# A hybrid decoder step on eight cores: the whole FFN with weight tiles stationary, weights fetched in rows of 4096 bytes

## The chip, the cores and the metric

One Trainium2 chip, the same program on all 8 of its cores (two dies of four). The metric is the device time of the slowest core in microseconds. Before the change three runs gave 322.12, 318.28 and 322.24 us, median 322.12. On each core TensorE multiplies (PE; its weight loads are PEld), VectorE is DVE, ScalarE is ACT, GpSimd is POOL and SyncE is SP, which here issues nearly all transfers. All arithmetic of this stage is fp32.

## The reference

One layer of a decoder step for 512 prompt tokens and 8 samples of 4 new tokens with the same weights: RMS norm, one combined projection, two attention branches (a forgetting attention over a paged cache, and a dilated window attention), a gated merge, an output projection with residual, and the FFN that this change touches:

```python
h = x + m @ w_out
u = rmsnorm(h, norm2_g)
return h + (jax.nn.silu(u @ w_gate) * (u @ w_up)) @ w_down
```

The model width is 1024, the FFN has 2816 columns. w_gate, w_up and w_down are 1024 x 2816, 1024 x 2816 and 2816 x 1024 fp32 numbers, 34.6 MB together.

## The kernel before, in words

Every core takes 64 of the 512 prompt tokens and one sample, 68 tokens in all, and runs the whole layer for them, so every core reads all weights. Features stand on the 128 partitions and tokens in the columns (KT = 8 tiles of 128 features). Keys and values of the prompt are computed by every core for all tokens.

**Weights.** They lie in DRAM as units of 128 partitions x 2048 fp32 numbers, 1 MB each, one row of 8192 bytes for each partition: 20 units for the projection (`win`), 4 `wo`, 4 `wx`, 33 for the FFN (`ff`). SP issues one transfer per unit, in the order in which TensorE uses them, into one of 16 places in SBUF (`FF_PLACES` for the FFN). In front of each it waits until the unit that lay in the place has been used (`wait_unit_used`), so that in the FFN it is at most 16 units ahead. TensorE waits for each unit's landing (`wait_unit`).

**The FFN.** After the merge (`branch_product`, `merged_tile`) VectorE makes `hT` (the residual), `uT = hT * g2` and the sums of squares, TensorE and ScalarE make 1/rms (`rstd`). The gate and up products have two forms. In the first (`step_products`, 16 units, two steps of 2 x 512 columns) the tokens are stationary and the weights move: for each feature tile `rows_p` has 64 prompt tokens stationary and 512 weight columns moving, `rows_s` the last 32 token columns and 256 weight columns. The result has tokens on the partitions; the norm is applied behind the product, and `hidden_turned` transposes the product of silu and up back. In the second (`narrow_products`, the last 6 blocks of 128 columns) weight tiles are stationary: `narrow` splits each 128 x 128 tile into two halves of 64 columns, with the 68 tokens moving, and takes the normed input `uN`. The down product (`down`, 11 units) is of this second form throughout. A list by hand (`MIX`) interleaves the three kinds of units on TensorE and in the transfers.

Each fp32 matmul of the code shows as two MATMUL and two LDWEIGHTS records in the trace, so a unit used by `narrow`, 32 matmuls, is 64 pairs of records; L947 is the line of `narrow`, L996 that of `rows_p`, L1002 that of `rows_s`, L400 the transfer of a unit.

Of the kernel before, what the change touches and what calls it, by code (L numbers as in the profile page):

```python
# [61 lines left out]
STEPS = ((512, 0), (512, 8))  # L62
# [25 lines left out]
def program(nc, x, late, win, wo, wx, ff, par, cst1, cst2, csel, cpage, pages, table, ltable, dk, dv, sk, sv,  # L88
# [4 lines left out]
    with ctx:  # L93
# [67 lines left out]
        f_p, f_s = at_("ffn_rows", CA + 1856, [512]), at_("ffn_rows_smp", CA + 2368, [256])  # L161
# [79 lines left out]
        rstds = at_("rstd2", SA, [2 + OW])  # L241
        rstd2, rstdT = rstds[:, 0:2], rstds[:, 2:2 + OW]
        y_T = at_("y_by_feature", SA + 528, [2, KT // 2 * OW])
        fN = [at_(f"ffn_narrow{i}", SA + 1080 + 72 * i, [OW]) for i in range(2)]
        hTsq, hTsum = at_("h_T_squared", SA + 1224, [KT, OW]), at_("h_T_square_sums", SA + 1768, [OW])
        uN = at_("normed_whole", CA, [KT, OW])
# [7 lines left out]

        def pair_of(j):

            return bank[j % 2][:, 0:2 * OW]
# [27 lines left out]
        f_ps, sg_ok, hid_ok, hidt_ps, hidt_ok = sem("ffn_in_psum"), sem("ffn_sigmoid_ready"), sem("hidden_rows_ready"), sem("hidden_T_in_psum"), sem("hidden_ready")  # L285
        hTq_ok, uN_ok, ng_ok, nh_ok = sem("residual_T_squares"), sem("normed_whole_ready"), sem("narrow_sigmoid_ready"), sem("narrow_hidden_ready")
# [56 lines left out]
        def wait_unit_used(eng, n):  # L343
# [3 lines left out]
            elif U_OF[GB] <= n < U_OF[GB] + 4:  # L347
                eng.wait_ge(main_ps, job_no[("g", 1, n - U_OF[GB])] + 1)
            elif n < U_WO:
                wait_block_used(eng, max(b for b in range(8) if U_OF[b] <= n))  # L350
            elif n < U_WX:
                eng.wait_ge(mo_ps, n - U_WO + 1)
            elif n < U_FF:
                eng.wait_ge(h_ps, 2)
            elif MIX[n - U_FF][0] == "d":
                eng.wait_ge(du_ps, MIX[n - U_FF][1] + 1)
            else:
                eng.wait_ge(f_ps, F_DONE[n - U_FF])


        def p_columns(a):
            return a.rearrange("p (c h t) -> p c h t", h=2, t=OWN)

        def p_tiles(a, n):
            return a.rearrange("p (h c) t -> p c h t", h=2, c=n // 2)[:, :, :, 0:OWN]

        def s_columns(a, groups):
            return a.rearrange("p (i j r) -> p i j r", i=2, j=4)[:, :, 0:groups, 32 - DS:32]

        def s_tiles(a, n):  # L370
            return a.rearrange("p (j i) t -> p i j t", i=2, j=n // 2)[:, :, :, OWN:OW]
# [4 lines left out]
        def _(sp):  # L376
            def unit(n):
# [139 lines left out]
        def _(act):  # L517
# [160 lines left out]
            nc.scalar.activation(rstds, bank[6][:, 0:2 + OW], ACT.Ln, bias=eps).then_inc(hln_ok, 1)  # L678
            act.wait_ge(hln_ok, 1)
            nc.scalar.activation(rstds, rstds, ACT.Exp, scale=-0.5).then_inc(hrs_ok, 1)  # L680
            act.wait_ge(hrs_ok, 1)

            def step_sigmoid(s):
                w, base = STEPS[s]
                gate, smp = (2, 5)[s], (4, 7)[s]
                act.wait_ge(f_ps, F_DONE[U_OF_FF["t", s, KT - 1] - U_FF])
                if s:
                    act.wait_ge(hidt_ps, 2 * s)
                nc.scalar.activation(f_p[:, 0:w], bank[gate][:, 0:w], ACT.Sigmoid, scale=rstd2[:, 0:1]).then_inc(sg_ok, 1)
                nc.scalar.activation(f_s, bank[smp][:, 0:256], ACT.Sigmoid, scale=rstd2[:, 1:2]).then_inc(sg_ok, 1)  # L690

            def step_hidden(s):
                w, base = STEPS[s]
                n = 2 * w // 128
                act.wait_ge(hidt_ps, 2 * s + 1)
                nc.scalar.copy(p_tiles(hid[:, base:base + n], n), p_columns(bank[2][:, 0:w])).then_inc(hidt_ok, 1)
                act.wait_ge(hidt_ps, 2 * s + 2)
                nc.scalar.copy(s_tiles(hid[:, base:base + n], n), s_columns(bank[(3, 0)[s]][:, 0:256], n // 2)).then_inc(hidt_ok, 1)

            def narrow_sigmoid(j):  # L700
                act.wait_ge(f_ps, F_DONE[U_OF_FF["n", j] - U_FF])
# [3 lines left out]
            narrow_sigmoid(0)  # L705
            narrow_sigmoid(1)
# [831 lines left out]
```

## Time and profile before

| | |
|---|---|
| time, median of 3 runs | 322.12 us (318.28 to 322.24) |
| the profiled execution | 323.06 us, span 321.0 us on core 6, the slowest (315.3 to 321.0 us over the cores) |
| TensorE | busy 293.2 us (91%), 3903 MATMUL and 3903 LDWEIGHTS records |
| VectorE, ScalarE, GpSimd | 100.7 us, 116.7 us, 26.0 us |
| traffic | 80.69 MB, mean 251 GB/s |
| chain that ended last | TensorE 86%, VectorE 6%, issue 4%, DMA 3% |

The span runs from the first to the last instruction of the slowest core; the time of the same execution is 2.06 us more. "Busy" counts pipelined matmuls by modelled ends, so it does not say that TensorE is at its peak. In the chain "issue" is time in which an engine waited for nothing that the profile shows.

### The profile page before, as it was taken

The page shows a single profiled execution, that of the slowest core. Times are in us where ns is not written, and L with a number is a line of the kernel's source. Part 1 is how long each engine was busy: PE and PEld are TensorE (multiplying, and loading weights), DVE is VectorE, ACT ScalarE, POOL GpSimd, SP SyncE. Part 2 cuts the span into 40 slices and gives each one's busy share as a digit, 9 for nine tenths or more (in the row PEclk, how much of TensorE's full clock was granted, in tenths as well). Part 3 has the DMA queues.
Part 4 walks back from the last instruction along what each step waited for, and adds up shares of the span by engine and source line. Part 5 has one row for each costly group of instructions (what it writes and reads, how often), then busy time and mean ns, then how long its engine had stood idle before and what let it go on. Part 6 is the DMA issues. An engine that isn't in the chain of part 4 may idle for free.

```text
span 321.0 us, 8503 instructions; the slowest of 8 cores (315.3 to 321.0 us)
## 1 busy us (share of the span) xinstructions
PE 293.2 (91%) x3903; PEld 220.6 (69%) x3903; DVE 100.7 (31%) x182; ACT 116.7 (36%) x179; POOL 26.0 (8%) x39
## 2 busy tenths in 40 slices
PE   0499999999999999899995999967799999999996
PEld 0289979888889699586873466866435556646896
DVE  0796210740016657297010562120400030000201
ACT  3665668783142656684212463300021011000200
POOL 3134010181120100000000000000000000000000
PEclk9999899988999999898998699997988888888999
DMA  7999926399258998299429999999999999999201
GB/s 151 315 349 329 353 77 241 101 300 278 117 156 262 273 171 165 71 301 310 180 80 282 333 336 345 317 335 340 342 337 341 313 334 338 340 341 350 106 4 39
DMA packets 14022, 80.69 MB, mean 251 GB/s; under 512 B 2790, under 2 KB 3238, under 8 KB 5986
## 3 DMA queue, kind: packets, MB, share of 16 engines
q1 hardware_dynamic: 12338, 75.53, 74.4%
q0 software_dynamic: 1216, 4.23, 4.3%
q8 instruction: 31, 0.51, 0.7%
q10 hardware_dynamic: 432, 0.38, 0.5%
q14 instruction: 5, 0.04, 0.0%
HBM read 79.29 MB, written 5.02 MB: 263 GB/s over the span
## 4 chain that ended last, share of the span: by engine, by line
PE 86%; DVE 6%; issue 4%; DMA 3%; ACT 1%; SPq 0%; DVEq 0%; ACTq 0%
PE psum L947 24%; PE psum L1020 12%; PE psum L996 10%; PE psum L1052 7%; PE psum L1177 7%; PE psum L1002 5%; PE psum L966 3%; DMA x_whole<-x 3%; PE psum L989 3%; DVE x_rest L740 3%; PE psum L1282 1%; DVE w_rest L730 1%; PE psum L1205 1%; PE psum L1272 1%; PE psum L1189 1%
## 5 line engine op out<-in xcount | busy, mean ns | idle before, releaser
L996 PE MATMUL psum<-unit_place,normed 128*64 128x512 f32 x128 | 34.4, 687 | 0.6 <-DVE normed L906 0.6
L947 PEld LDWEIGHTS psum<-x_own_normed,unit_place 128*64 128x64 f32 x768 | 23.7, 138 | 6.1 <-issue 5.6
L947 PE MATMUL psum<-x_own_normed,unit_place 128*64 128x68 f32 x768 | 24.8, 225 | 3.3 <-issue 3.3
L947 PEld LDWEIGHTS psum<-hidden,unit_place 128*64 128x64 f32 x704 | 22.5, 144 | 0.7 <-issue 0.7
L947 PE MATMUL psum<-hidden,unit_place 128*64 128x68 f32 x704 | 23.0, 230 | 0.0
L730 DVE TENSOR_TENSOR w_rest<-unit_place,w_rounded 128x2048 fp32r<-128x2048 f32 x8 | 18.1, 2285 | 13.1 <-ACT w_rounded L528 8.3
L996 PEld LDWEIGHTS psum<-unit_place,normed 128*64 128x64 f32 x128 | 9.8, 154 | 17.5 <-issue 17.4
L1020 PE MATMUL psum<-x_rounded,w_rounded 128*128 128x258 f32 x128 | 19.2, 307 | 1.5 <-ACT w_rounded L528 1.5
L1020 PEld LDWEIGHTS psum<-x_rounded,w_rounded 128*128 128x128 f32 x128 | 17.5, 207 | 3.0 <-ACT w_rounded L528 2.6
L1002 PE MATMUL psum<-unit_place,normed 128*32 128x256 f32 x256 | 18.1, 431 | 0.0
L1020 PE MATMUL psum<-x_rest,w_rounded 128*128 128x258 f32 x128 | 17.4, 288 | 0.0
L1020 PE MATMUL psum<-x_rounded,w_rest 128*128 128x258 f32 x128 | 17.3, 286 | 0.1
L1002 PEld LDWEIGHTS psum<-unit_place,normed 128*32 128x32 f32 x256 | 8.2, 120 | 13.2 <-issue 7.8
L1020 PEld LDWEIGHTS psum<-x_rest,w_rounded 128*128 128x128 f32 x128 | 16.5, 196 | 0.0
L1020 PEld LDWEIGHTS psum<-x_rounded,w_rest 128*128 128x128 f32 x128 | 16.2, 192 | 0.4 <-DVE w_rest L730 0.4
L947 PEld LDWEIGHTS psum<-normed_whole,unit_place 128*64 128x64 f32 x384 | 13.9, 156 | 2.7 <-issue 2.7
L528 ACT CAST w_rounded<-unit_place 128x2048 fp32r<-128x2048 f32 x8 | 15.0, 1897 | 1.1 <-DMA unit_place<-win 1.1
L866 DVE CUSTOM_DVE_ANT_0 probs<-psum,consts_masks 128x512 f32<-128x512 f32 x8 | 5.5, 692 | 31.1 <-PE psum L968 28.4
L606 ACT ACTIVATE values<-psum,x_rstd_by_token 128x512 f32<-128x512 f32 x8 | 5.5, 688 | 26.9 <-PE psum L1177 21.2
L947 PE MATMUL psum<-normed_whole,unit_place 128*64 128x68 f32 x384 | 14.8, 245 | 0.0
L926 DVE TENSOR_TENSOR ffn_narrow<-psum,ffn_narrow 128x68 f32<-128x68 f32 x6 | 1.4, 227 | 42.7 <-ACT ffn_narrow L704 42.7
L947 PE MATMUL psum<-merged,unit_place 128*64 128x68 f32 x256 | 9.9, 246 | 5.2 <-issue 5.2
(261 smaller groups left out, 444.1 us busy)
## 6 DMA issues: line engine op xcount, KB each, us to landing
unit_place<-ff SPq DMA_DIRECT2D x33, 1024.0 KB, 19.7
unit_place<-win SPq DMA_DIRECT2D x20, 1024.0 KB, 12.0
unit_place<-wo SPq DMA_DIRECT2D x4, 1024.0 KB, 15.3
unit_place<-wx SPq DMA_DIRECT2D x4, 1024.0 KB, 19.8
x_whole<-x SPq DMA_DIRECT2D x4, 516.0 KB, 11.0
win_k<-sk SPq DMA_DIRECT2D x1, 2040.0 KB, 23.3
win_v<-sv SPq DMA_DIRECT2D x1, 2040.0 KB, 31.1
dsw_sample_keys<-dk SPq DMA_DIRECT2D x1, 1280.0 KB, 7.7
```

Source lines behind the costliest of these rows:

```text
L528: nc.scalar.copy(wh[:, q % 2], ring_raw[place_of(n)]).then_inc(wh_ok, 1)
L606: nc.scalar.activation(vr[:, br, t], bank[b], ACT.Copy, scale=rxT[:, t:t + 1]).then_inc(main_used, 1)
L730: V.tensor_tensor(ring_rest[s], ring_raw[s], wh[:, q % 2].bitcast(f32), ALU.subtract).then_inc(wl_ok, 1)
L740: V.scalar_tensor_tensor(xl[:, k], xs[:, k], g1[:, k:k + 1], xh[:, k].bitcast(f32), ALU.mult, ALU.subtract).then_inc(xl_ok, 1)
L947: i = mm(out[g:g + 64], w_[:, g:g + 64], x_, start=start, stop=stop, **kw)
L966: i = mm(score_bank(n), QB[:, n], kT[:, n, 0:TP], start=True, stop=(n >= NP))
L989: i = mm(bank[4 + hf][:, 0:n], headw, sq[r % 2][:, hf * HN:hf * HN + n], start=True, stop=True)
L996: i = mm(out[64 * h:64 * h + 64, 0:n], x_[:, 0:OWN], w_[:, n * h:n * h + n], start=first, stop=last)
L1002: i = mm(out[32 * j:32 * j + 32, 0:256], x_[:, S0:OW], w_[:, 256 * j:256 * j + 256], start=first, stop=last, skip_group_check=True)
L1020: i = mm(bank[bank_of(j) + hf][:, 0:HN], w_part((KF, KDW)[br], k)[a][:, m * 128:m * 128 + 128], xpart[e][:, k, hf * HN:hf * HN + HN], star ...
L1052: i = mm(bank[bank_of(j + t)], xpart[e][:, k, t * 128:t * 128 + 128], w_part((VF, VDW)[br], k)[a], start=(h + a + e == 0 and k == 0), stop ...
L1177: i = mm(bank[b], xpart[e][:, k, t * 128:t * 128 + 128], w_part(blk[br], k)[a], start=(n == 0 and k == 0), stop=(n == 2 and k == KT - 1))
```

## The change

All 22 blocks of 128 FFN columns now take the second form: `ffn_products(j)` multiplies one block of gate and one of up, weight tiles stationary, from one unit. The input is `uT`, without the norm. Behind the product VectorE multiplies gate and up of the block (128 x 136, from PSUM) by 1/rms (`gate_and_up_scaled`), ScalarE takes the sigmoid of the gate, VectorE makes two more products into `hidden`. Four PSUM banks go round, so block j waits for the scaling of block j-4. The down product follows whole after the last block. `step_products`, `narrow_products`, `hidden_turned`, the transposes, `uN` and `MIX` are gone. Order and number of the units (22 + 11 = 33) and the 16 places are as they were.

All weight units, those of the projection, the merge and the output included, are laid out in DRAM as two halves of 128 rows x 4096 bytes, and one transfer per unit reads both.

```diff
-T_, N_, D_ = (lambda s, p: [("t", s, p), ("t", s, p + 1)]), (lambda j: [("n", j)]), (lambda i: [("d", i)])
-MIX = (T_(0, 0) + T_(0, 2) + N_(0) + T_(0, 4) + N_(1) + T_(0, 6) + N_(2) + T_(1, 0) + N_(3) + T_(1, 2) + N_(4) + D_(0) + T_(1, 4) + N_(5) + D_(1) +
-       T_(1, 6) + [("d", i) for i in range(2, MF // 2)])
-U_OF_FF = {m: U_FF + i for i, m in enumerate(MIX)}
-F_DONE = [len([m for m in MIX[0:i + 1] if m[0] != "d"]) for i in range(len(MIX))]
-NN, ND_ = 6, MF // 2
-D_TILES = [0, 2, 4, 6, 16, 18, 20, 8, 10, 12, 14]
-N_UNITS = U_FF + len(MIX)
+U_DN = U_FF + MF
+N_UNITS = U_DN + MF // 2
 UNIT = 2048
 
 
...
                     src = wo[n - U_WO]
                 elif n < U_FF:
                     src = wx[n - U_WX]
+                elif n < U_DN:
+                    src = ff[n - U_FF]
                 else:
-                    src = ff[n - U_FF]
-                sp.dma_start(unit_2d[s], src).then_inc(w_in[s], 16)
+                    src = dn[n - U_DN]
+                sp.dma_start(unit_2d[s].rearrange("p (h c) -> p h c", h=2), src.rearrange("h p c -> p h c")).then_inc(w_in[s], 16)
...
+            nc.scalar.activation(rstdT, rstdT, ACT.Exp, scale=-0.5).then_inc(hrs_ok, 1)
+            for j in range(MF):
+                act.wait_ge(gn_ok, j + 1)
                 if j >= 2:
                     act.wait_ge(nh_ok, j - 1)
-                nc.scalar.activation(fN[j % 2], pair_of(j)[:, 0:OW], ACT.Sigmoid).then_inc(ng_ok, 1)
...
+                nc.scalar.activation(sN[j % 2], gN[j % 2][:, 0], ACT.Sigmoid).then_inc(ng_ok, 1)
             act.wait_ge(ya_ok, 1)
             act.dma_start(y[:, 0:4 * OW], y_T[:, 0]).then_inc(stored, 16)
...
+            for j in range(MF + 1):
+                if j < MF:
+                    dve.wait_ge(f_ps, j + 1)
+                    if j >= 2:
+                        dve.wait_ge(nh_ok, j - 1)
+                    V.tensor_tensor(gN[j % 2], ffn_bank(j)[:, 0:2 * OW].rearrange("p (a n) -> p a n", a=2),
+                                    rstdT.rearrange("p (a n) -> p a n", a=1).to_broadcast([128, 2, OW]), ALU.mult).then_inc(gn_ok, 1)
+                if j:
+                    i = j - 1
+                    dve.wait_ge(ng_ok, i + 1)
+                    dve.wait_ge(gn_ok, i + 1)
+                    step.done(V.tensor_tensor(sN[i % 2], gN[i % 2][:, 0], sN[i % 2], ALU.mult))
                     step.wait()
-                    V.scalar_tensor_tensor(f, u_, r, f, ALU.mult, ALU.mult).then_inc(hid_ok, 1)
-
-            def narrow_hidden(j):
-                dve.wait_ge(ng_ok, j + 1)
-                step.done(V.tensor_tensor(fN[j % 2], pair_of(j)[:, 0:OW], fN[j % 2], ALU.mult))
-                step.wait()
-                V.tensor_tensor(hid[:, 16 + j], pair_of(j)[:, OW:2 * OW], fN[j % 2], ALU.mult).then_inc(nh_ok, 1)
...
+            def ffn_products(j, k_tiles):
+
+                n = U_FF + j
                 wait_unit(pe, n)
+                for g in range(2):
+                    for k in k_tiles:
+                        at = 256 * k + 128 * g
+                        if j + g == 0:
+                            pe.wait_ge(un_ok, 1 + k // 4)
+                        i = narrow(ffn_bank(j)[:, OW * g:OW * g + OW], unit_2d[place_of(n)][:, at:at + 128], uT[:, k], start=(k == 0), stop=(k == KT - 1))
+                return i
+            for j in range(MF):
+                if j >= 4:
+                    pe.wait_ge(gn_ok, j - 3)
+                ffn_products(j, range(KT)).then_inc(f_ps, 1)
...
+            for p in range(0, MF, 2):
+                n = U_DN + p // 2
                 wait_unit(pe, n)
...
+                pe.wait_ge(nh_ok, p + 2)
...
+    half_rows = lambda w: c_(w.reshape(-1, 128, 2, UNIT // 2).transpose(0, 2, 1, 3))
```

TensorE from the last unit of the output projection into the FFN, before (`merged` and `normed` are the inputs of the two stages; a row with x32 is one unit of weights taken by `narrow`, and its 32 matmuls are 64 pairs of records):

```order
L947 MATMUL psum<-merged,unit_place_106 64x68 x32
L996 MATMUL psum<-unit_place_115,normed 64x512 x4
L996 MATMUL psum<-unit_place_116,normed 64x512 x4
L1002 MATMUL psum<-unit_place_115,normed 32x256 x8
L1002 MATMUL psum<-unit_place_116,normed 32x256 x8
L1370 MATMUL psum<-consts_first,h_T_square_sums 64x1 x2
L1372 MATMUL psum<-consts_first,h_T_square_sums 32x1 x4
L1373 MATMUL psum<-h_T_square_sums,consts_first 128x68
L996 MATMUL psum<-unit_place_109,normed 64x512 x4
L996 MATMUL psum<-unit_place_110,normed 64x512 x4
L1002 MATMUL psum<-unit_place_109,normed 32x256 x8
L1002 MATMUL psum<-unit_place_110,normed 32x256 x8
```

and with the change:

```order
L890 MATMUL psum<-merged,unit_place_104 64x68 x32
L890 MATMUL psum<-normed,unit_place_113 64x68 x32
L1264 MATMUL psum<-h_T_square_sums,consts_first 128x68
L890 MATMUL psum<-normed,unit_place_114 64x68 x32
L890 MATMUL psum<-normed,unit_place_107 64x68 x32
L890 MATMUL psum<-normed,unit_place_108 64x68 x32
```

In place of four rows that hold 8 to 16 matmuls per unit, each unit from the first on is one row of 32 matmuls; the line of `narrow` is now L890, and the row of the mean is L1264.

The end of the FFN on TensorE, before (the last step and the first of the down units behind it; `ffn_rows` are transposed there):

```order
L996 MATMUL psum<-unit_place_114,normed 64x512 x4
L1002 MATMUL psum<-unit_place_113,normed 32x256 x8
L1002 MATMUL psum<-unit_place_114,normed 32x256 x8
L947 MATMUL psum<-hidden,unit_place_101 64x68 x32
L947 MATMUL psum<-hidden,unit_place_102 64x68 x32
L1319 MATMUL psum<-consts_first,ffn_rows 128x128 x4
L1319 MATMUL psum<-consts_first,ffn_rows_smp 128x128 x2
L947 MATMUL psum<-hidden,unit_place_107 64x68 x32
L947 MATMUL psum<-hidden,unit_place_108 64x68 x32
```

and with the change, where the last gate and up blocks go over into the down product:

```order
L890 MATMUL psum<-normed,unit_place_109 64x68 x32
L890 MATMUL psum<-normed,unit_place_110 64x68 x32
L890 MATMUL psum<-hidden,unit_place_111 64x68 x32
L890 MATMUL psum<-hidden,unit_place_112 64x68 x32
L890 MATMUL psum<-hidden,unit_place_99 64x68 x32
```

Here too the wide products and the transposes went, and rows of 32 matmuls follow on each other without anything between.

## Rows read from the trace of the kernel before

**Rows 1.** The page: engines, then granted clock and DMA in 40 slices of the span.
```profile
PE 293.2 (91%) x3903; PEld 220.6 (69%) x3903; DVE 100.7 (31%) x182; ACT 116.7 (36%) x179; POOL 26.0 (8%) x39
...
PEclk9999899988999999898998699997988888888999
DMA  7999926399258998299429999999999999999201
```

**Rows 2.** Chain of waits in the FFN stage and the end: start, us, what.
```profile
227.89 3.65 PE psum L996 x16
...
240.83 2.39 PE psum L947 x64
...
304.10 13.99 PE psum L947 x448
318.11 0.44 DVE y_by_feature L938
```

**Rows 3.** Windows by stage: busy us of each engine (count), PEclk, DMA share, GB/s.
```profile
220.00:228.00 8.00, 5.52 (x132) 5.26 (x130) 1.14 (x3) 0.00 (x0) 0.00 (x0) 0.84 0.99 341
241.00:268.00 27.00, 27.00 (x342) 13.89 (x338) 3.66 (x10) 3.02 (x6) 0.00 (x0) 0.81 0.99 326
304.00:318.00 14.00, 14.00 (x449) 13.89 (x448) 0.44 (x1) 0.59 (x2) 0.00 (x0) 0.95 0.02 5
```

**Rows 4.** Tile view of the weight places: when their transfers are issued, unit of 1 MB.
```profile
L400 SPq DMA_DIRECT2D unit_place<-ff x33: 327/328/678, 175.2 to 279.5; - x33
```

**Rows 5.** DMA view of 293:304 us: GB/s in 40 slices of 0.275 us.
```profile
GB/s 357 328 238 387 417 358 328 298 387 447 179 447 477 387 268 477 417 387 477 298 298 179 149 60 30 30 30 0 0 0 60 0 0 0 0 0 0 0 0 0
```

**Rows 6.** The page, DMA queues: packets, MB, share of 16 engines.
```profile
q8 instruction: 31, 0.51, 0.7%
```

**Rows 7.** TensorE in order of time, merge stage, core 6: [idle before <- releaser].
```profile
211.12 1.34 PE L947 MATMUL psum<-attended,unit_place 128*64 128x68 f32 x37 [0.85 <-issue]
212.24 2.83 PE L947 MATMUL psum<-merged,unit_place 128*64 128x68 f32 x89
218.37 5.64 PE L947 MATMUL psum<-merged,unit_place 128*64 128x68 f32 x127 [3.31 <-issue]
225.88 1.40 PE L947 MATMUL psum<-merged,unit_place 128*64 128x68 f32 x40 [1.88 <-issue]
```

**Rows 8.** The same, core 3.
```profile
219.08 6.76 PE L947 MATMUL psum<-merged,unit_place 128*64 128x68 f32 x127 [3.31 <-issue]
226.93 1.29 PE L947 MATMUL psum<-merged,unit_place 128*64 128x68 f32 x36 [1.09 <-issue]
```

**Rows 9.** DMA queues in 218.4:223.2 us, nothing on q8.
```profile
q1 hardware_dynamic: 215, 1.58, 96.9%
```

**Rows 10.** DMA queues in 223.2:224.6 us.
```profile
q8 instruction: 1, 0.02, 5.7%
```

**Rows 11.** DMA queues in 173.7:178.6 us, nothing on q8.
```profile
q1 hardware_dynamic: 560, 1.65, 103.9%
```

**Rows 12.** DMA queues in 178.6:179.7 us.
```profile
q8 instruction: 1, 0.02, 5.5%
```

**Rows 13.** DMA queues in 304:318 us.
```profile
q8 instruction: 4, 0.07, 1.8%
```

**Rows 14.** DMA view, issues: KB each, us from issue to landing.
```profile
fox_pages_and<-table,page_rows POOLq DMA_INDIRECT x2, 5.6
page_numbers<-pages POOLq DMA_DIRECT2D x1, 4.0 KB, 8.9
page_logf_rows<-ltable,page_head_row POOLq DMA_INDIRECT x1, 7.3
```

**Rows 15.** Groups of instructions: count, busy, mean ns, idle before.
```profile
L926 DVE TENSOR_TENSOR ffn_narrow<-psum,ffn_narrow 128x68 f32<-128x68 f32 x6 | 1.4, 227 | 42.7 <-ACT ffn_narrow L704 42.7
```

**Rows 16.** The same for 227.8:318.3 us, ScalarE.
```profile
L680 ACT ACT_TABLE_LOAD x1 | 1.3, 1283 | 0.0
```

More of the change, by code:

```diff
@@ L85, with program @@
 G_KF, G_KD, G_KDS, G_QF, G_QD, G_QDS = range(6)
-def program(nc, x, late, win, wo, wx, ff, par, cst1, cst2, csel, cpage, pages, table, ltable, dk, dv, sk, sv,
+def program(nc, x, late, win, wo, wx, ff, dn, par, cst1, cst2, csel, cpage, pages, table, ltable, dk, dv, sk, sv,
             y, k_new, v_own, v_smp, lf_own, lf_smp, win_k, win_v):
@@ L990, in mean @@
                 i.then_inc(ms_ps, 1)
-            def rows_p(out, x_, w_, first, last):
-                n = w_.shape[1] // 2
-                for h in range(2):
-                    i = mm(out[64 * h:64 * h + 64, 0:n], x_[:, 0:OWN], w_[:, n * h:n * h + n], start=first, stop=last)
-                return i
-            def rows_s(out, x_, w_, first, last):
-                for j in range(w_.shape[1] // 256):
-                    i = mm(out[32 * j:32 * j + 32, 0:256], x_[:, S0:OW], w_[:, 256 * j:256 * j + 256], start=first, stop=last, skip_group_check=True)
-                return i
             def wide(n, k):
@@ L1350, in narrow_products @@
-            def narrow_products(j):
-                n = U_OF_FF["n", j]
-                wait_unit(pe, n)
-                if j == 0:
-                    pe.wait_ge(uN_ok, 1)
-                if j >= 2:
-                    pe.wait_ge(nh_ok, j - 1)
-                w_ = unit_2d[place_of(n)]
-                for g in range(2):
-                    for k in range(KT):
-                        at = 256 * k + 128 * g
-                        i = narrow(pair_of(j)[:, OW * g:OW * g + OW], w_[:, at:at + 128], uN[:, k], start=(k == 0), stop=(k == KT - 1))
-                i.then_inc(f_ps, 1)
@@ L1391, in down @@
                         for m in range(4):
[L1392 to L1413 removed]
+                            i = narrow(bank[4 + q][:, m * OW:m * OW + OW], wide(n, t % 2)[:, 512 * q + 128 * m:512 * q + 128 * m + 128], hid[:, t],
+                                       start=(t == 0 and m == 0), stop=(t == MF - 1), skip_group_check=True)
+                    if p == MF - 2 and q == 0:
+                        i.then_inc(d_ps, 1)
+                i.then_inc(du_ps if p < MF - 2 else d_ps, 1)
 def constants(core):
@@ L1483 @@
     wx = c_(np.stack(by_two(a_(w_out)[0], range(KT))))
-    half = FFN // 2
-    gu = np.stack([tiles(a_(w)[0]).reshape(KT, 128, 2, half) for w in (w_gate, w_up)], 2)[list(range(KT))]
-    steps = [gu[..., 512 * s:512 * s + 512].reshape(KT, 128, UNIT) for s in range(len(STEPS))]
-    last = [h * half // 128 + 8 + c for h in range(2) for c in range(3)]
     pairs = np.stack([tiles(a_(w)[0]).reshape(KT, 128, MF, 128) for w in (w_gate, w_up)], 2)
-    rows = [h * half // 128 + 4 * s + c for s in range(len(STEPS)) for h in range(2) for c in range(4)] + last
-    down = by_two(a_(w_down)[0], [rows[p + e] for p in D_TILES for e in range(2)])
-    narrow = [pairs[:, :, :, t].transpose(1, 0, 2, 3).reshape(128, UNIT) for t in last]
-    ff = c_(np.stack([{"n": narrow, "d": down}[m[0]][m[1]] if m[0] != "t" else steps[m[1]][m[2]] for m in MIX]))
+    ff = c_(np.stack([pairs[:, :, :, t].transpose(1, 0, 2, 3).reshape(128, UNIT) for t in range(MF)]))
+    dn = c_(np.stack(by_two(a_(w_down)[0], range(MF))))
+    half_rows = lambda w: c_(w.reshape(-1, 128, 2, UNIT // 2).transpose(0, 2, 1, 3))
     vec = lambda v: a_(v)[0].reshape(-1, 128).T
@@ L1505 @@
     xp, rows = a_(x_prompt)[0], window_rows()
-    shared = {"win": win, "wo": wo, "wx": wx, "ff": ff, "par": par, "table": table, "ltable": ltable}
+    shared = {"win": half_rows(win), "wo": half_rows(wo), "wx": half_rows(wx), "ff": half_rows(ff), "dn": half_rows(dn), "par": par, "table": table, "ltable": ltable}
     in_maps = []
@@ L1516 @@
     nc = bacc.Bacc("TRN2", target_bir_lowering=False)
-    ins = ["x", "late", "win", "wo", "wx", "ff", "par", "cst1", "cst2", "csel", "cpage", "pages", "table", "ltable", "dk", "dv", "sk", "sv"]
+    ins = ["x", "late", "win", "wo", "wx", "ff", "dn", "par", "cst1", "cst2", "csel", "cpage", "pages", "table", "ltable", "dk", "dv", "sk", "sv"]
     outs = {"y": (128, KT * OW), "k_new": (128, 2 * NP, OW), "v_own": (OWN, 2, W), "v_smp": (DS, 2, W), "lf_own": (OWN, H), "lf_smp": (DS, H),
```

150 lines of the change are left out of this document (14 added, 136 removed).

## Prediction, as it was put on record before the changed kernel had run

> **What bounds the kernel now.** I read the page first. TensorE is busy 91% of the span, and from slice 22 (it begins at 169 us) to slice 37 (it ends at 297 us) every DMA digit is 9 [rows 1]: the second half, with the FFN, streams weights without a pause. In the chain of waits the FFN stage is TensorE alone, from the first product at 227.89 us to the last, 304.10 + 13.99 = 318.1 us: 90.2 us for 33 units [rows 2]. Behind it stand one VectorE operation and the store; the span of 321.0 us ends 2.9 us after the last matmul [rows 2].
>
> The windows by stage give the second resource [rows 3]: from 241 to 268 us TensorE is full at a granted clock of 0.81 while 326 GB/s arrive; from 304 to 318 us nothing arrives any more. The last FFN unit is issued at 279.5 us [rows 4], and the rates die out some 6.3 us into the window that starts at 293 us [rows 5]: the weights are in at about 299 us. So TensorE is late by 19 us against the transfers, and that is all a faster product could win.
>
> The third is small on the page and decides my forecast. Queue q8, "instruction", carries 31 packets of 0.51 MB together, 16.5 KB each [rows 6]. TensorE has 3903 + 3903 records [rows 1], 7806 / 31 = 252 for each packet, and the merge stage, which is made of `narrow` alone, stops "for nothing that the profile shows" at just that interval: 37 + 89 = 126 matmul records after 211.12 us an idle 3.31 us, 127 records after 218.37 us an idle 1.88 us [rows 7]. With its weight load each record is two instructions, so this is every 256. I read these stops as TensorE waiting for its next block of instructions. The DMA view agrees: in 218.4 to 223.2 us q8 carries nothing [rows 9], in the next 1.4 us it carries its packet [rows 10], and TensorE goes on at 225.88 us. The block of 127 records that began at 218.37 us therefore cost 7.51 us, the one before 218.37 - 211.12 = 7.25 us, one on core 3 226.93 - 219.08 = 7.85 us [rows 7, 8]. In the tail, with idle transfers, q8 moves four packets in 14 us [rows 13] and nothing stops: 448 records in 13.99 us, 4.0 us for each 128 [rows 2].
>
> **The change part by part.**
>
> *Wide products and transposes out, `narrow` in.* All 33 units become 64 pairs each, 2112 pairs, and 2 for the mean. At the tail's pace of 13.99 / 448 = 31.2 ns a unit takes 2.0 us, at a clock of 0.81 it takes 2.39 us [rows 2]. As arithmetic the stage is 66 to 79 us in place of 90.2 us: it would end at 294 to 307 us, and not ahead of the last unit's landing and its own 2.0 us, 301 us.
>
> *Instructions.* The price on the other side. Before, the wide form kept the instruction rate low (2 units are 8 + 16 matmuls in the order, 48 pairs); in no stretch from 241 to 268 us is TensorE idle. Now every 128 pairs need a new packet. At 225.88 us a block begins; 40 of its pairs belong to the merge [rows 7], 88 to the FFN. 2026 pairs stay, and some 30 waits as instructions of their own (an estimate from the code), 15.9 blocks. As long as weights stream, a block takes L, later 4.0 us. With weights until 299 us the last matmul ends at 299 + (15.9 - (299 - 225.9 - L) / L) x 4.0 us.
> What L will be beside rows of 4096 bytes no row shows. From above: 7.25 to 7.85 us, as seen beside 8192 bytes. From below: 4.0 us, the tail, where a block is never late. Two rows lie nearer. In 173.7 to 178.6 us the queue moved 560 packets, most of them short, as many bytes (1.65 MB) as the 215 of rows 9 in a stretch as long, and q8 carried its packet only behind it, as there [rows 9, 11, 12]: the wait follows bytes or time, not the number of rows ahead. And the 4 KB of page numbers, fetched beside x, whose rows are 4128 bytes (2 x 516 numbers), took 8.9 us to land; the page sums beside 8192-byte rows took 7.3 us, page gathers beside nothing 5.6 us [rows 14]. I take L = 6.8 us, near the seen values and a little lower since the row in hand is shorter. Then the last matmul ends at 299 + (15.9 - 9.75) x 4.0 = 323.6 us, 5.5 us later than before. With 7.25 us it is 326.2 us, with 6.0 us 317.9 us.
> The Trainium skill, "DMA: Bandwidth & Descriptors", section Queues, rings and completion order, says that each DMA engine goes round its queues packet by packet. If the packet were the row here, halving it would halve the wait; that is the second rival.
>
> *Scaling behind the product.* For each block VectorE gets one operation of 136 columns and two of 68, ScalarE one of 68: at 227 ns for 68 columns on VectorE [rows 15] some 0.8 us and, estimated alike, 0.2 us per block of at least 2.0 us, beside TensorE. Four banks give three blocks of slack. The first scaling needs 1/rms: mean product after the first unit, Ln, a table load of 1.28 us [rows 16], Exp, an estimated 2 to 3 us together, under blocks 1 to 3 (at least 6.0 us). If that cover went, it would cost under 1 us, once. The last `hidden` is needed ten down units after it is made. Cost: nothing.
>
> *Transfers.* Same bytes, order and places. TensorE takes a unit every 3.4 us at L = 6.8, the transfers every 3.1 us (1 MB at 341 GB/s), with 16 places in between and some 10 units landed when the FFN starts (299 - 227.9 us are 23 units of 3.1 us): unit 16 is used at about 285 us and unit 32 can be issued then, 14 us ahead of 299 us. No starving. Whether rows of 4096 bytes stream at another rate no row shows for these units; bounds of 3% either way move the end of streaming by 4 us at most, and the last matmul by 4 x (1 - 4.0 / 6.8) = 1.6 us.
>
> *Elsewhere.* The projection's order is untouched. The waits for instructions of rows 7 stay as they are if L does.
>
> **Sum.** Last matmul 323.6, end of span + 2.9 = 326.5 us. The profiled execution took 2.06 us more than its span and stands 0.94 us above the median: 326.5 + 2.1 - 0.9 = **327.6 us**, 1.7% slower. This case's own range, L from 6.0 to 7.4 us: 322 to 331 us.
>
> **The rivals.**
>
> *A. The instruction wait is hidden.* In the tail a packet is always there in time [rows 13]. If that held through the FFN, because the stops of the merge stage have a cause of their own, the last matmul would end with the weights, at 301 to 303 us, the span at 305 us, the time would be **306 us**. For it: the FFN before shows no idle time. Against it: there a packet lasts some 8 us, and where it lasts 4 us under load TensorE stops [rows 7, 8]. The Trainium skill, "Runtime: NRT & Kernel Launch", section Instruction fetch mechanics, has the next 16 KiB fetched while the current ones run and calls the crossing mostly hidden. By that rule A would be the outcome; the trace agrees in the tail and differs in the merge stage.
>
> *B. Short rows let the instruction packet in sooner.* If the 4.9 us until q8 starts [rows 9, 10] halve, L is 4.8 us, and the stops ahead of the FFN lose up to 2.4 us each, 4 to 5 us in all. The last matmul again ends at 302 to 303 us: **306 us** too. For it: two queues share engines, and something in front of the packet is now cut finer. Against it: rows 11 and the page numbers. It decides from L of about 5.6 us down, where the time falls under 319 us.
>
> *C. The clock falls.* TensorE works 4.0 and waits 2.8 us of each block. In 220 to 228 us, with such stops, the mean granted clock was 0.84 [rows 3]; the 127 records took 5.64 us there in place of 4.0, on core 3 6.76 us [rows 7, 8], more than a clock of 0.81 makes of them (2 x 2.39 us), so part of them ran at the lower level of 1.2 GHz; still under L. If the low level held, 128 pairs would take 7.9 us (4.0 us x 2), more than L: 9.3 blocks until 299 us counted from the block of 225.88 us, 7.6 left x 4.0 us = 329.4 us, span 332.3 us, **333 us**, 3.5% slower. It decides from where a block's own work exceeds 6.8 us. Against it: once slow, TensorE is nearly always busy, and the clock came back each time.
>
> **How the numbers follow.** What this kernel's measurement can tell from no change is about 2%, 315.7 and 328.6 us. Main case 0.50, of which 0.30 below 328.6 us and 0.20 above; A 0.12 and B 0.26, both faster; C 0.12, slower. Faster 0.38, same 0.30, slower 0.32. The time is the main case's. The range has to reach A and B and leaves out part of C and the thin ends: 304 to 332 us.
>
> **What would show it.** Right: between 233 and 299 us TensorE stops 2 to 3 us each 128 matmul records of `narrow`, for "issue", blocks last 6 to 7.4 us; about 36 instruction packets in place of 31 (2114 pairs against some 1500 are 1230 instructions, 4.8 packets); after 299 us 20 to 27 us of `narrow` without a stop; weights land at about 299 us as before. B: the same stops gone or under 1 us, those at 215 and 224 us too. A: no stops in the FFN, but the old ones ahead of it. C: granted clock under 0.7 over the stage. Wrong would be any wait of TensorE for `gate_and_up_scaled` or for a unit before 295 us.

## The result, and the profile after

The changed kernel takes 331.99 us (330.24 to 334.86, 4 runs), the kernel before in the same session 322.18 us (318.28 to 323.22): 3.8% slower, ratio 1.038 with a 95% interval of 1.020 to 1.056, which is wide (the two medians stand 3.0% apart). The forecast was 327.6 us, 1.7%. Measured again beside the experiments it stood at 331.47 us, ratio 1.042 (1.036 to 1.048), and that settles that it is slower by over 3%. In some executions the cores of one die show a lower granted clock and take some per cent longer; every ratio here leaves those out.

The page of the slowest core, core 4, whose span is 328.4 us of an execution of 330.57 us. The rows answer to [rows 1] and [rows 6]; then three groups (count, busy and mean ns, idle time before them and what ended it).

```profile
PE 279.6 (85%) x4519; PEld 241.9 (74%) x4519; DVE 107.3 (33%) x227; ACT 117.4 (36%) x187; POOL 25.8 (8%) x39
...
PEclk9999999999999999999999999968867768888888
DMA  6999935289439987399069999999999999995001
...
q8 instruction: 35, 0.57, 0.7%
...
L890 PE MATMUL psum<-normed,unit_place 128*64 128x68 f32 x1408 | 56.5, 254 | 18.8 <-issue 18.4
...
L666 ACT ACTIVATE gate_sigmoid<-gate_and_up_scaled 128x68 f32<-128x68 f32 x22 | 5.7, 260 | 63.9 <-DVE gate_and_up_scaled L869 63.9
L869 DVE TENSOR_TENSOR gate_and_up_scaled<-psum,rstd 128x136 f32<-128x136 f32 x22 | 6.6, 300 | 58.5 <-PE psum L890 56.0
```

TensorE is busy 13.6 us less and the kernel is slower: 18.4 us of idle time in front of the gate and up products are "issue", and DVE and ACT idle because TensorE does. The chain of waits on core 4 (start, us, what) shows the rhythm, to be held against [rows 2, 7]:

```profile
238.59 6.00 PE psum L890 x127
...
252.68 6.00 PE psum L890 x125
...
259.34 4.68 PE psum L890 x127
264.02 2.44 issue
266.46 6.00 PE psum L890 x127
273.42 4.69 PE psum L890 x127
...
292.30 4.69 PE psum L890 x127
296.99 1.82 issue
298.81 26.86 PE psum L890 x744
325.67 0.03 issue
```

From 259.34 to 266.46 us a block of 127 records works 4.68 us and waits 2.44: 7.12 us. ("Block" is from here on what TensorE executes from one instruction packet: 256 of its instructions, some 127 matmul records with their weight loads, and the stop behind them.) Each stretch of 127 records ends in a stop, until 298.81 us; from there 744 records follow without one. The waits of TensorE in 230 to 326 us hold nothing else (us, times, longest):

```profile
PE psum L890 <- issue: 18.4, 11, 2.6
```

One block in the DMA view, 252.7 to 256.8 us and then to 258.2 us; in the first stretch q8 carries nothing, in the second its packet, and TensorE goes on at 259.34 us, as in [rows 9, 10]:

```profile
q1 hardware_dynamic: 354, 1.36, 97.8%
```

```profile
q1 hardware_dynamic: 112, 0.45, 97.3%
q8 instruction: 1, 0.02, 4.5%
```

Counted over all cores and the 88 blocks of the stage that end before the last weights: the packet starts 4.45 us after the block is entered (8 in 10 between 3.9 and 5.0), 90 KB have then passed on each DMA engine (the bytes of all packets that start in between, over 16), and a block lasts 6.86 us (6.3 to 7.3). The packet itself takes 1.02 us, and 1.40 us behind it the next block begins: 4.45 + 1.02 + 1.40 = 6.87 us. TensorE's own work runs beside all of this, so a block that works longer stops less and lasts the same. Below, "wait", "KB ahead" and "block" are these three.

### The profile page after: what moved, and what is told of

It is laid out like the page before. It is cut to its first block, busy times and chain, and to the rows that moved or that the text cites. A ratio compares the mean times of both kernels' runs of the same rounds, so it can differ in the third digit from the quotient of the medians.

```text
span 328.4 us, 9848 instructions; the slowest of 8 cores (321.9 to 328.4 us)
## 1 busy us (share of the span) xinstructions
PE 279.6 (85%) x4519; PEld 241.9 (74%) x4519; DVE 107.3 (33%) x227; ACT 117.4 (36%) x187; POOL 25.8 (8%) x39
## 4 chain that ended last, share of the span: by engine, by line
PE 81%; issue 10%; DMA 4%; ACT 3%; DVE 1%; SPq 0%; ACTq 0%; DVEq 0%
PE psum L890 37%; PE psum L950 15%; PE psum L1107 7%; PE psum L982 7%; DMA unit_place<-win 4%; PE psum L932 2%; PE psum L909 2%; ACT w_rounded L509 2%; PE psum L1212 1%; PE psum L1135 1%; PE psum L1202 1%; PE psum L1185 1%; PE psum L1001 1%; PE psum L1125 1%; PE psum L1119 1%
## 5 line engine op out<-in xcount | busy, mean ns | idle before, releaser
L890 PE MATMUL psum<-normed,unit_place 128*64 128x68 f32 x1408 | 56.5, 254 | 18.8 <-issue 18.4
L890 PEld LDWEIGHTS psum<-normed,unit_place 128*64 128x64 f32 x1408 | 54.4, 165 | 20.8 <-issue 20.6
L890 PEld LDWEIGHTS psum<-x_own_normed,unit_place 128*64 128x64 f32 x768 | 23.5, 137 | 8.6 <-issue 8.2
L890 PE MATMUL psum<-x_own_normed,unit_place 128*64 128x68 f32 x768 | 24.8, 224 | 5.8 <-issue 5.8
L666 ACT ACTIVATE gate_sigmoid<-gate_and_up_scaled 128x68 f32<-128x68 f32 x22 | 5.7, 260 | 63.9 <-DVE gate_and_up_scaled L869 63.9
L869 DVE TENSOR_TENSOR gate_and_up_scaled<-psum,rstd 128x136 f32<-128x136 f32 x22 | 6.6, 300 | 58.5 <-PE psum L890 56.0
L890 PE MATMUL psum<-hidden,unit_place 128*64 128x68 f32 x704 | 25.0, 243 | 0.0
L890 PEld LDWEIGHTS psum<-hidden,unit_place 128*64 128x64 f32 x704 | 24.8, 157 | 0.1
L950 PEld LDWEIGHTS psum<-x_rounded,w_rest 128*128 128x128 f32 x128 | 16.9, 198 | 0.0
L890 PE MATMUL psum<-merged,unit_place 128*64 128x68 f32 x256 | 10.3, 253 | 3.9 <-issue 3.9
L890 PEld LDWEIGHTS psum<-merged,unit_place 128*64 128x64 f32 x256 | 10.0, 165 | 4.1 <-issue 4.1
```

Source lines behind the costliest of these rows:

```text
L666: nc.scalar.activation(sN[j % 2], gN[j % 2][:, 0], ACT.Sigmoid).then_inc(ng_ok, 1)
L869: V.tensor_tensor(gN[j % 2], ffn_bank(j)[:, 0:2 * OW].rearrange("p (a n) -> p a n", a=2), rstdT.rearrange("p (a n) -> p a n", a=1).to_broa ...
L890: i = mm(out[g:g + 64], w_[:, g:g + 64], x_, start=start, stop=stop, **kw)
L950: i = mm(bank[bank_of(j) + hf][:, 0:HN], w_part((KF, KDW)[br], k)[a][:, m * 128:m * 128 + 128], xpart[e][:, k, hf * HN:hf * HN + HN], star ...
```

## The experiments

The kernel before stood at 317 to 320 us beside these runs; each ratio is to it.

### The packet, the rows and the size of a transfer

Two theories at first: P, the packet waits behind whole transfers; F, behind a fixed amount or time.

Weights in rows of 8192 bytes again:

```
-sp.dma_start(unit_2d[s].rearrange("p (h c) -> p h c", h=2), src.rearrange("h p c -> p h c"))...
+sp.dma_start(unit_2d[s], src)...
```

> The changed kernel with its weights in rows of 8192 bytes again; nothing else differs. Theory P (TensorE waits for its next 256 instructions, and their packet waits behind the share of one to two whole weight transfers on its DMA engine, 64 KB each in either form): blocks of 128 pairs still take 6.6 to 7.2 us while weights stream, since a share stays 64 KB; the time stays within 1.5% of the changed kernel, 328 to 333 us. If the 4096-byte rows stream slower by themselves (330 in place of 337 GB/s between 180 and 290 us in the two traces), the last weights land some 2 us earlier and 1 us of time comes back. Rival R (the packet waits for a number of rows): the wait before the packet doubles to some 9 us, blocks take 11 us, time over 360 us.

331.33 us, ratio 1.044 (1.033 to 1.055). Wait 4.50 us, 93 KB ahead, block 6.92 us: R falls. The stream ran at 337 GB/s in 235 to 290 us, in the changed kernel at 332. Half as many rows, the same bytes, the same time.

Two transfers of 512 KB, then four of 256 KB, for a unit (waits adapted):

```
+for h in range(2):
+    sp.dma_start(unit_2d[s][:, 1024 * h:1024 * h + 1024], src[h]).then_inc(w_in[s], 16)
```

> The changed kernel, each unit of weights fetched by two transfers of 512 KB (one for each half of a row) in place of one of 1 MB; rows of 4096 bytes as before. Theory P: the share of a transfer on a DMA engine is 32 KB, so the packet waits 2.0 to 2.6 us in place of 4.5, a block takes 2.3 + 1.0 + 1.4 = 4.7 us (at the least the 4.0 us of its own work), TensorE keeps up with the weights; last matmul some 3 us behind the last landing, 304 to 308 us, time 306 to 311 us. Theory F (the packet waits for a fixed amount in flight on the engine, or a fixed time): blocks stay at 6.6 to 7.2 us, time 329 to 334 us.

330.46 us, ratio 1.040 (1.031 to 1.049). Wait 4.45 us, 90 KB ahead, block 6.87 us. P falls.

> The changed kernel, each unit of weights fetched by four transfers of 256 KB. Theory P: the wait falls to 1.0 to 1.5 us, a block is bound by its own 4.0 us, no stop of TensorE for instructions is left over 0.5 us; time 305 to 310 us, unless four issues per unit (each 0.4 to 0.9 us on the SP queue, against 3.1 us for 1 MB) thin out the stream; then the weights land later and the time follows them. Theory F: blocks stay at 6.6 to 7.2 us, time 329 to 334 us.

366.33 us, ratio 1.144 (1.129 to 1.159): four issues per unit thin the stream, as the last clause allowed. The row of 235 to 290 us (busy us of each engine, clock, DMA share, GB/s) on core 3, the slowest, has 245 GB/s; over the eight cores it is 242 to 300:

```profile
235.00:290.00 55.00, 33.33 (x807) 32.18 (x809) 10.39 (x37) 6.00 (x15) 0.00 (x0) 0.84 1.04 245
```

On average the wait grew to 5.17 us with 86 KB ahead. With a slower stream it lasts longer and the bytes stay: it is an amount, not a time.

### Less arithmetic, the same instructions

```
-narrow(ffn_bank(j)[:, OW * g:OW * g + OW], ..., uT[:, k], ...)
+narrow(ffn_bank(j)[:, OW * g:OW * g + OW // 2], ..., uT[:, k, 0:OW // 2], ...)
 (and the same in the down products)
```

> The changed kernel with 34 of 68 moving columns in every product of the FFN: the other tokens are left out, instructions, waits and transfers stay the same in number. If the fetch of instructions sets the pace (P and F alike), a block still takes 6.6 to 7.2 us while weights stream, since wait 4.5 + packet 1.0 + start 1.4 us hold none of the arithmetic; only the tail, 5 to 6 blocks at 4.0 us, may get shorter by up to 0.7 us each: 327 to 331 us. Theory W (the stops are a matter of TensorE's own work or of its granted clock, and go with less work): blocks shorten with the work, time 310 us or less.

349.9 us, ratio 1.103 (1.095 to 1.112): both theories missed the time. The granted clock fell, 1.00 in 200 to 220 us, 0.55 in 235 to 295, 0.50 behind it (core 3, columns as above):

```profile
200.00:220.00 20.00, 15.00 (x428) 13.22 (x425) 3.11 (x11) 3.93 (x11) 0.00 (x0) 1.00 0.99 343
235.00:295.00 60.00, 56.16 (x1089) 55.67 (x1087) 11.29 (x51) 5.41 (x19) 0.00 (x0) 0.55 1.00 330
305.00:330.00 25.00, 25.00 (x474) 25.00 (x472) 1.05 (x5) 0.26 (x1) 0.00 (x0) 0.50 0.01 2
```

The block is 6.94 us and the wait 4.30, the numbers of P and F, but the chain on core 3 shows that the fetch did not set this pace:

```profile
234.44 3.92 PE psum L890 x128
238.36 3.64 issue
242.00 7.04 PE psum L890 x127
249.05 0.10 issue
249.15 7.04 PE psum L890 x127
```

In the first stretch, with the clock at 1.00 while TensorE works, it works 3.92 us and stops for 3.64 us, so with half the columns the stop is there. At the lower clock its own work takes 7.04 us and the stop has shrunk to 0.10 us: now the work sets the block, and it happens to be as long as wait, packet and start together. Only the blocks ahead of the fall speak for P and F, this one and one each on cores 1 and 7, with stops of 3.10 and 3.37 us. Nor is W tested, for the work hardly shrank: at a clock of 1.00 128 records take 3.92 us here and 4.00 us with all 68 columns (core 3 of the changed kernel, from 235.33 us). What settles W is the run without late transfers, below.

Behind the weights 474 records take 25.0 us, 6.75 us for each 128, in place of 3.7 to 4.4. This is rival C of the prediction, met in another kernel, and its tail is worse than C had it: C counted 4.0 us a block there, since TensorE is then always busy, but here it was busy for all of the 25.0 us and the clock stayed at 0.50.

### Fewer bytes on their way

Two transfers a unit with a semaphore each, and a limit on what is in flight:

```
+if n >= U_WO:
+    m, g = divmod(2 * n + h - 3, 2)        # 2 in place of 3 for 1 MB
+    sp.wait_ge(w_in[2 * place_of(m) + g], 16 * use_of[m] + 16)
```

> The changed kernel with each unit in two transfers of 512 KB, and from the attention's output weights on a transfer is issued only when the one three before it has landed: at most 1.5 MB on its way, 96 KB on each DMA engine, on average nearer 80. In the runs so far the packet waited behind 95 to 110 KB per engine whatever the rows (8192 or 4096 bytes) and the size of a transfer (1 MB, 512 KB or 256 KB). Theory Q (it waits behind what has been handed to its engine, up to some 100 KB): the wait is 3.5 to 4.2 us, a block 6.0 to 6.6 us, time 323 to 328 us if the stream keeps its rate of 330 GB/s. Theory D (the 4.5 us are a delay of the fetch itself whenever an engine is busy at all): blocks stay at 6.6 to 7.2 us, time 328 to 334 us.

The runs scattered too far for a ratio, 329.42 to 345.4 us; the profiled execution's spans are 317.9 to 327.3 us. Wait 2.92 us, 54 KB ahead, block 5.62 us as long as TensorE seldom waited for weights too (3.1 us, 56 KB and 6.0 us over all 132 blocks ahead of the last weights): D falls and Q has the direction, but the wait is shorter than its 3.5 us. (The 95 to 110 KB in the expectation were read from single blocks; over all cores it is 86 to 93.) The stream fell to 290 GB/s, weights landed at 312 to 322 us and set the end.

> The same with at most two transfers of 512 KB on their way, 64 KB for each engine at most, some 48 on average. Theory Q: the wait is 1.8 to 2.8 us, a block 4.3 to 5.3 us; TensorE keeps up with the weights. The price is a stream with holes: a new transfer starts some 2 us after the landing that releases it while only 512 KB (1.6 us) are left, so 10 to 25% of the rate may go; at -10% the weights land at 306 us and the time is 312 us, at -25% it is 325 us. Theory D: blocks stay at 6.6 to 7.2 us, time over 330 us.

373.1 us, ratio 1.161 (1.153 to 1.168). Wait 2.23 us with 33 KB ahead, so Q again. But the stream fell to 220 GB/s, a third off where I had allowed a quarter, and TensorE waits for weights instead (core 2, 230 to 290 us):

```profile
PE psum L895 <- DMA unit_place<-ff: 28.8, 11, 4.4
```

### No late transfers

```
 def unit(n):
+    if n >= U_FF + RING + EXTRA:
+        return
```

> The changed kernel without the transfers of the last 17 of its 33 FFN units; their products read what lies in the same places. Instructions are the same in number and order. If the stops come from transfers ahead of the instruction packet (P, F, Q and D alike), they end when the last transfer has landed, near 246 us, and from there a block takes its own 4.0 us: 13.9 blocks, last matmul at about 302 us, time 304 to 309 us. If the stops belong to TensorE's instructions alone, blocks stay at 6.9 us to the end and the time is over 335 us.

307.75 us, a single run. On core 1, the slowest, the last transfer landed at 252 us:

```profile
237.29 4.00 PE psum L893 x128
241.29 3.01 issue
244.31 5.64 PE psum L893 x127
249.94 0.25 issue
250.19 52.67 PE psum L893 x1772
```

A stop of 3.01 us, one of 0.25 us, then 1772 records in a row at 29.7 ns, 3.8 us for each 128. The same instructions in the same order do not stop where nothing streams. Together with the packets, which start only when some 90 KB have passed, this shows the transfers ahead of the packet as the cause.

### Another queue for the weights

```
-for n in range(U_WX, N_UNITS): unit(n)                       (SyncE)
+for n in range(U_WX, U_FF): unit(n)                          (SyncE)
+for n in range(U_FF, N_UNITS): unit(n)                       (GpSimd, pool.dma_start, semaphores of its own)
```

> The changed kernel with the 33 FFN units issued from GpSimd's queue (its descriptors are written by software) in place of SyncE's; rows, sizes and order stay. Theory Q (bytes handed to an engine): the wait before the instruction packet stays 4 to 5 us, blocks 6.6 to 7.2 us, time 329 to 336 us, more if GpSimd issues too slowly for the stream. Rival H (the 100 KB ahead of the packet are held by the way SyncE's queue is fed): the wait shrinks to under 3 us, blocks to 4.0 to 5.5 us, time 306 to 315 us.

332.38 us, ratio 1.043 (1.038 to 1.049). Wait 4.48 us, 92 KB ahead, block 6.92 us. H falls: between these two queues it does not matter which one carries the weights.

### The rows by themselves, in the kernel before

```
-sp.dma_start(unit_2d[s], src)...
+sp.dma_start(unit_2d[s].rearrange("p (h c) -> p h c", h=2), src.rearrange("h p c -> p h c"))...
```

> The kernel before with its weights in rows of 4096 bytes, the other part of the change by itself. In the runs so far rows of 8192 or 4096 bytes left the wait before an instruction packet at 95 to 110 KB per DMA engine, and the stream at 337 or 332 GB/s. So the weights may land 1 to 2 us later, with TensorE 19 us behind them: nothing, time within 1% of the kernel before. Rival: if the short rows have a part of the 4% that the change costs, 1% or more shows here.

318.35 us, ratio 1.005 (1.001 to 1.008). The rows have half a per cent of it, at most 0.8; the new form of the FFN has the rest, as the run of the changed kernel with rows of 8192 bytes shows too, at 1.044.

### Half the instructions

```
-i = mm(out[g:g + 64], w_[:, g:g + 64], x_, ...)            (2 weight loads, 2 products)
+top = lambda a: a.bitcast(bfloat16).rearrange("p (n two) -> p n two", two=2)[:, :, 1]
+i = mm(out[g:g + 64], top(w_[:, g:g + 64]), top(x_), ...)  (1 and 1)
```

> The changed kernel with each product of the FFN in one pass over the upper 16 bits of weights and activations, read in place: the same transfers, tiles and 68 moving columns, half the instructions (32 pairs for a unit in place of 64) and half the arithmetic; accuracy is given up. The run with 34 of 68 columns also halved the arithmetic, with all instructions, and gained nothing. Theory of the instruction count: 8.6 blocks of 128 pairs at 6.9 us, or at 7.9 us if the granted clock falls to the lower level, are 59 to 68 us, less than the 71 us in which weights still come: TensorE waits for weights, the last matmul ends 1 to 3 us behind the last landing, time 304 to 309 us. Rival (TensorE is slowed by the landing weights themselves, whatever it executes): time over 318 us.

310.63 us, ratio 0.977 (0.969 to 0.984), 1.6 to 3.1% under the kernel before and just over the expected range. q8 carries 27 packets, and the largest wait of TensorE in 228 to 310 us is for weights (core 5):

```profile
q8 instruction: 27, 0.44, 0.6%
```

```profile
PE psum L1251 <- DMA unit_place<-dn: 21.4, 11, 2.7
PE psum L1251 <- issue: 12.0, 4, 3.7
```

Each packet of 256 instructions is still waited for (3.7 us at the longest), but there are half as many. Against the run with 34 columns this isolates the count, since both halve the arithmetic. Their ratios, 1.103 and 0.977, hold the low clock of the former too, so it is better read at the end of the stage: with all instructions the last matmul ends some 38 us behind the last weights (some 22 us with all columns), with half of them 1 us (means of the cores).

### Can the kernel before have the shorter wait?

The limit of 1.5 MB, and of 1 MB, around its merge stage only:

```
+if U_WO <= n < U_FF + 12:      # the two later runs: U_WX + 2 to U_FF + 5; U_FF to U_FF + 4
+    m, g = divmod(2 * n + h - 3, 2)
+    sp.wait_ge(w_in[2 * place_of(m) + g], 16 * use_of[m] + 16)
```

> The kernel before, rows of 4096 bytes, units in two transfers of 512 KB, and from the attention's output weights to the twelfth FFN unit at most three of them on their way (1.5 MB). With that limit the wait before an instruction packet was 2.9 us on average in place of 4.5. The merge stage stops three to four times for its instructions: 1.2 to 1.6 us less each, 3 to 5 us in all. The stream loses 12% for some 30 us, so weights land 4 us later, at 303 to 306 us, still 10 us ahead of the last matmul. Time 1.0 to 1.5% under the kernel before (313 to 316 us if that stands at 318). If the limit makes a unit late for the merge or the first FFN products, the gain is lost: within 0.5%.

321.78 us, ratio 1.011 (1.006 to 1.016): a miss. The three blocks of the merge stage took 5.38 us each in place of 6.93, the FFN began 5.6 us earlier (mean over the cores), and the weights landed at 310 us on average in place of 301. The gain was real and was paid back by the stream: the limit held for some 90 us (the transfers of 145 to 237 us on core 4), not 30.

> The same with at most two transfers on their way (1 MB) in that stretch. The wait was 2.4 us with it, and the stops of the merge stage would be under 0.8 us each: 5 us in all. But the stream fell to 220 GB/s: over 30 us it loses 10 us, weights land at 309 to 313 us, level with a last matmul at 313 us, and an early FFN unit may come late. Time between 1.5% under and 1% over the kernel before; likeliest 0.5% under.

338.36 us, ratio 1.064 (1.059 to 1.070): blocks of 4.44 us, FFN 10.3 us earlier, weights at 324 us. The same, stronger.

> The kernel before, rows of 4096 bytes, two transfers of 512 KB a unit, and the limit of three on their way from the third unit of the merge weights to the fifth FFN unit only. With the longer limit the blocks of the merge stage took 5.2 us in place of 7.0, but the last weights landed at 304 to 315 us in place of 295 to 305, level with TensorE. Shorter: the merge stage still gains 3 to 4 us, the stream loses 14% for 30 us, 4 us, the last landing is at 307 us on average and TensorE's last matmul at 309 to 313 us. Time 0.5 to 1.2% under the kernel before. If the weights are late again: 0 to 1% over.

319.26 us, ratio 1.002 (0.997 to 1.007). Merge blocks 6.30 us, weights at 303 us.

> The same with the limit for the first four FFN units only. Fewer of the three stops fall under it: 1 to 3 us of them come back, the stream loses 2 us, which nobody waits for. Time 0 to 1% under the kernel before; if the backlog issued ahead of the limit is still in front of the packets at 200 to 225 us, no difference.

320.74 us, ratio 1.009 (1.005 to 1.014); merge blocks 6.13 us, weights at 302 us, mean last matmul 308 us against 310 us with plain rows of 4096 bytes, yet the time is not shorter. It is that of the slowest core, and there nothing was gained: core 4, with blocks of 7.3 us in its merge stage, spans 319.1 us, against 318.1 us for the slowest with plain rows of 4096 bytes. None of these beats the kernel before.

### Why 3.8% and not 1.7%

Both kernels again, unchanged, beside each other.

> The kernel before, unchanged, profiled beside the next run. The change cost 3.8% where the forecast had 1.7%. Theory K (the granted clock weighs on the kernel before and not on the changed one): where this kernel runs near 317 us its FFN stage is granted a clock near 1.0 in place of 0.81 and takes 82 to 86 us in place of 90.2 us, since TensorE is never idle in it; a block of the changed kernel waits for its packet at either clock. Rival: the clock of the FFN stage is 0.81 here too and the stage takes 90 us; the difference then lies ahead of it.

> The changed kernel, unchanged. Theory K: 330 to 333 us here as there, 4.0 to 4.5% over the kernel before if that stands near 317.5 us; L 6.6 to 7.1 us, after the last weights 3.75 us a block where the clock is 1.0, 4.4 where it is 0.81. Rival (the whole program follows the chip): 326 to 328 us, 2.5 to 3.5% over.

The kernel before took 318.13 us here. In the profiled execution, of 317.55 us, cores 4 to 7 span 308.9 to 315.3 us and cores 0 to 3 306.4 to 310.2 us. The chain on core 4, the slowest, to be held against [rows 2]:

```profile
231.54 3.65 PE psum L996 x16
...
243.26 2.04 PE psum L947 x64
...
300.62 11.96 PE psum L947 x397
312.60 0.44 DVE y_by_feature L938
```

Its FFN stage lasts 312.6 - 231.5 = 81.1 us, not 90.2, and a unit of 64 pairs 2.04 us, not 2.39: K's clock near 1.0. It is so on both dies: on the eight cores the stage takes 80.8 to 85.2 us at a mean clock of 0.98 to 1.00, where in the first trace it took 86.2 to 90.4 us at 0.85 to 0.90. The changed kernel takes 331.47 us (329.69 to 333.05, 6 runs), block 6.79 us, within 0.6 us of the first session. From the first pair of traces to this one the last matmul moves, in the mean of the cores, from 315.7 to 307.9 us before the change and from 322.2 to 320.3 us with it. So the kernel before follows the granted clock and the changed one much less, and the ratio moves with the session. K holds for the second ratio. It does not explain the miss in the first session, where the forecast was made from a kernel at the low clock (0.81 in 241 to 268 us [rows 3]) and the changed one was measured beside it; that part is below.

## Why the prediction was right, and where it was wrong

**What bounds it, and the mechanism** held, with L: 6.8 us taken, 6.86 measured; 36 packets forecast, 35 found; weights at 299 us forecast, 295 to 305 on the eight cores. On core 4 the run without stops begins at 298.81 us, forecast 299. No wait for `gate_and_up_scaled` and none for a unit: scaling and places cost nothing, as said. Arithmetic shrank as said, and was worth nothing. One sign was read too narrowly: the stops on core 4 are 0.65 to 2.60 us, not 2 to 3, because a block's own work takes 4.7 to 6.0 us there and not 4.0. That moved no block's end, since the packet sets it.

**The failed term is the tail**, (15.9 - 9.75) x 4.0 us = 24.6 us. Core 4 had six blocks left, counted by 256 instructions (the 744 records of the chain are 5.8; some records are missing from the trace), and took 26.86 us: 4.40 to 4.65 us a block. So the number of blocks was nearly right and the price of one was not. The windows of 304 to 318 us on core 4 and 308 to 325 us on core 3 show why:

```profile
304.00:318.00 14.00, 14.00 (x408) 14.00 (x406) 0.00 (x0) 0.00 (x0) 0.00 (x0) 0.81 0.02 5
```

```profile
308.00:325.00 17.00, 17.00 (x582) 17.00 (x580) 0.44 (x1) 0.00 (x0) 0.00 (x0) 1.00 0.02 4
```

At a clock of 0.81 128 pairs take 14.0 / 408 x 128 = 4.39 us, at 1.00 17.0 / 582 x 128 = 3.74 us. I had 4.0 us from a row at 0.95 [rows 3], though 2.39 us a unit, 4.8 us for 128 pairs, stood in [rows 2]. Core 4 kept 0.81 to the end; core 3, at 1.00, had its weights 3 us later, at 305 us, and its last matmul ended at 325.4 us, as late as that of core 4. So a right price for core 4's clock would not have been enough: I took one core's figures for every term, where the end is that of the worst of eight.

**The sum** then closes: last matmul 325.67 in place of 323.6 us, +2.1; from there to the time 4.9 in place of 5.0 us, -0.1; and the profiled execution lies 1.4 us under the median where I had put it 0.9 us over, +2.4. Together 4.4 us, 327.6 to 332.0. That last term has no mechanism: I carried over how the profiled run of the kernel before stood to its median. More than half of the miss in microseconds is therefore scatter of the runs, and a smaller miss there would have been luck.

**Rival A** is refuted by 11 stops. The Trainium skill, "Runtime: NRT & Kernel Launch", section Instruction fetch mechanics, calls the crossing into the next 16 KiB mostly hidden: the trace agrees where nothing streams (1772 records without a stop) and differs at 332 GB/s (6.86 us for 256 instructions whose own work is 4.0 to 6.0 us).

**Rival B** is refuted: 90 KB ahead with rows of 4096 bytes, 93 KB with 8192. The Trainium skill, "DMA: Bandwidth & Descriptors", section Queues, rings and completion order, has an engine go round its queues a packet at a time, a packet being several descriptors (9 to 17 typically). If a descriptor is a row here, a packet of 9 rows of 8192 bytes is an estimated 72 KB and one of 17 rows of 4096 bytes 68 KB. That the length of a row moves nothing agrees with such a packet; whether one packet spans several transfers, as the 86 KB ahead with transfers of 16 KB on each engine would need, no run shows. Neither the length of a row nor the size of a transfer moves the amount.

**Rival C** did not come: over 241 to 268 us the mean clock of core 4 was 0.74. The work of some blocks took 5.6 to 6.0 us in place of 4.0 to 4.7, still less than the 6.86 us that a block lasts. What it looks like when the low level holds, the run with 34 columns shows.

**Open**: what makes it 90 KB. It follows what is in flight when that is limited (54 and 33 KB) and nothing else that was tried. Open too is why no packet starts before the block ahead of it has begun: even with nothing streaming it is 0.0 to 1.1 us behind it (core 4, from 303.46 us on).

## What to carry to other kernels

Count instructions per byte fetched: here 256 instructions of TensorE cost 6.9 us beside a full stream and 3.8 us beside none, so a form with less arithmetic and more instructions lost. Where a stage is bound so, fewer instructions gain, and fewer columns in the same instructions do not. Limiting the bytes in flight shortens the wait, but costs more of the stream than it gives, and for a kernel on several cores each term needs its value on the core that ends last.

## What the runs showed of the hardware that was not expected

- The wait before an instruction packet is an amount, 86 to 93 KB per DMA engine, for rows of 4096 or 8192 bytes, transfers of 256 KB to 1 MB, and SyncE's or GpSimd's queue.
- Fewer columns for TensorE made the program slower: with 34 of 68 columns the granted clock stayed at its lower level of 1.2 GHz (0.50), 6.75 us for 128 pairs against 3.74 us for 128 pairs with twice the columns at 1.00. At the same clock of 1.00 half the columns save next to nothing, 3.92 us against 4.00 us for a block's records.
- Four issues of 256 KB a unit in place of one of 1 MB brought the stream from 332 to 269 GB/s (mean of the cores), two issues left it at 331.
- At most 1.5 MB in flight left 290 GB/s, at most 1 MB 221 GB/s.
